# Two of VectorE's sixteen second-norm dot products split between GpSimd (product) and ScalarE (sum)

**Profiler page.** The page is one execution under the profiler, slowest core; times in us unless marked ns, Lnnn a source line. Parts: engine busy times, 40 slices in busy tenths (PEclk is TensorE's granted clock), DMA queues, the critical chain, the costliest instruction groups (busy, mean ns, idle before and its releaser), DMA issues.

```text
span 376.8 us, 4419 instructions; the slowest of 8 cores (372.3 to 376.8 us)
## 1 busy us (share of the span) xinstructions
PE 276.7 (73%) x1466; PEld 171.2 (45%) x1466; DVE 242.7 (64%) x569; ACT 147.1 (39%) x372; POOL 103.0 (27%) x106
## 2 busy tenths in 40 slices
PE   6798989999999998971767656197563456665664
PEld 1556657567777666871745322053221332222222
DVE  2669988678999897591897345953438834333352
ACT  1533223599385712021376323242322532222223
POOL 2000000233594000065145644036422172240000
PEclk9999999999999999596788899869755585555556
DMA  7999999989999999999999999999999999999980
GB/s 180 290 347 327 323 331 293 326 228 320 302 326 337 299 287 344 334 312 317 342 342 318 338 337 330 325 329 335 331 336 337 338 324 333 330 339 320 337 300 32
DMA packets 21450, 117.54 MB, mean 312 GB/s; under 512 B 2482, under 2 KB 2482, under 8 KB 11954
## 3 DMA queue, kind: packets, MB, share of 16 engines
q0 software_dynamic: 9504, 67.11, 53.3%
q1 hardware_dynamic: 11778, 50.08, 41.7%
q10 hardware_dynamic: 146, 0.07, 0.1%
HBM read 117.00 MB, written 0.26 MB: 311 GB/s over the span
## 4 chain that ended last, share of the span: by engine, by line
DMA 35%; PE 26%; DVE 21%; ACT 6%; issue 4%; another core or an unknown queue 3%; POOL 3%; POOLq 0%; DVEq 0%; SPq 0%; ACTq 0%
DMA ring<-in_experts,expert 15%; DMA ring<-in_experts,half_row 8%; DMA ring_more<-in_experts,expert 7%; PE bank L1603 6%; DMA wa_raw<-in_w_a 3%; PE bank L1561 3%; DVE score L957 2%; DVE best L955 2%; PE bank L1242 2%; DMA x<-in_x 2%; DVE ada_raw L837 2%; PE bank L1244 2%; PE bank L1243 2%; PE bank L1543 2%
## 5 line engine op out<-in xcount | busy, mean ns | idle before, releaser
L1603 PE MATMUL bank<-ring,diag 128*64 128x256 f32 x352 | 66.0, 516 | 44.6 <-ACT diag L806 37.7
L1211 DVE CUSTOM_DVE_ANT_0 dot_junk<-ring,h_tok 128x1024 f32<-128x1024 f32 x44 | 53.1, 1224 | 53.8 <-DMA ring<-in_experts,expert 51.9
L558 POOL DMA_INDIRECT ring<-in_experts,expert x42 | 49.1, 1168 | 95.0 <-PE bank L1603 47.6
L1603 PEld LDWEIGHTS bank<-ring,diag 128*64 128x64 f32 x352 | 34.4, 180 | 78.9 <-issue 75.8
L1603 PE MATMUL bank<-ring_more,diag 128*64 128x256 f32 x160 | 35.6, 575 | 27.2 <-ACT diag L806 27.2
L802 ACT ACTIVATE gelu<-dots 128x1 f32<-128x1 f32 x64 | 12.8, 200 | 86.6 <-DVE dots L1211 82.2
L1211 DVE CUSTOM_DVE_ANT_0 dot_junk<-ring_more,h_tok 128x1024 f32<-128x1024 f32 x20 | 24.3, 1227 | 25.6 <-DMA ring_more<-in_experts,expert 25.2
L1603 PEld LDWEIGHTS bank<-ring_more,diag 128*64 128x64 f32 x160 | 17.4, 201 | 45.9 <-issue 44.5
L558 POOL DMA_INDIRECT ring_more<-in_experts,expert x20 | 20.4, 1019 | 45.1 <-PE bank L1603 34.8
L523 POOL TENSOR_TENSOR wv_lo<-wv_raw,wv_hi 128x512 fp32r<-128x512 f32 x5 | 6.3, 1280 | 77.2 <-ACT wv_hi L609 68.8
L806 ACT ACTIVATE diag<-half_sum,coef 128x64 f32<-128x64 f32 x64 | 22.2, 348 | 13.2 <-PE bank L1603 10.6
(11 more groups left out here) (294 smaller groups left out, 504.8 us busy)
## 6 DMA issues: line engine op xcount, KB each, us to landing
ada_raw<-in_ada SPq DMA_DIRECT2D x16, 512.0 KB, 14.8
wa_raw<-in_w_a SPq DMA_DIRECT2D x8, 896.0 KB, 11.0
ada_early<-in_ada SPq DMA_DIRECT2D x12, 512.0 KB, 13.7
wqo_raw<-in_w_qo SPq DMA_DIRECT2D x8, 512.0 KB, 9.3
wout<-in_wout SPq DMA_DIRECT2D x4, 1024.0 KB, 11.7
wq<-in_wq SPq DMA_DIRECT2D x4, 1024.0 KB, 12.6
wg<-in_g SPq DMA_DIRECT2D x4, 1024.0 KB
ada_wide<-in_ada SPq DMA_DIRECT2D x3, 1024.0 KB, 12.0
```

The costliest lines, as they stand in the source:

```text
L558: pool.indirect_dma_start(out=ring_slot(n), out_offset=None, in_=experts, in_offset=bass.IndirectOffsetOnAxis(ap=expert[:, pair, k:k + 1], ...
L1211: V.tensor_tensor_reduce(out=dot_junk[:, n % 2, :], in0=ring_slot(n)[:, 0:D], in1=h2_tok[:, :], scale=1.0, scalar=0.0, op0=ALU.mult, op1=A ...
L1603: ins = mm(y_bank[k][below(half), 0:D // 4], diag[:, n % 2, :], v[:, c], start=(n == 0), stop=(n == SLOTS - 1))
```

**Timings so far.**

- time, median of 3 runs: 376.25 us (375.36 to 389.57)
- the profiled execution: its own time: 378.8 us
- its span on the slowest core (core 3): 376.8 us (the eight cores: 372.3 to 376.8)
- busy share: PE, DVE, ACT, POOL: 73%, 64%, 39%, 27%
- bytes read from HBM per core, mean rate: 117.00 MB, 311 GB/s
- mean granted TensorE clock, core 3: 0.816
- costliest VectorE group: 44 expert dot products: 53.1 us busy, 1224 ns each

**Task.**

```python
ada = silu(c) @ w_ada + b_ada                       # 1024 -> 6 * 1024
sh1, sc1, g1, sh2, sc2, g2 = split(ada, 6)
h = rmsnorm(x, norm1_g) * (1 + sc1) + sh1
...                                                 # mixing: mLSTM and sparse attention -> y
x = x + g1 * (y @ w_out)
h2 = rmsnorm(x, norm2_g) * (1 + sc2) + sh2          # sh2: the shift that the change is about
x = x + g2 * peer(h2)                               # 8 heads, top 16 of 128 x 128 product keys each
out = rmsnorm(x, final_g)
```

**Patch.** The products of sums 24 and 25 are done by GpSimd, in place, in a stretch where it has nothing else to do, and ScalarE sums each by a Copy with an accumulated output, between its copy of the sc2 row and its copies of the projection. VectorE's sum 26 stands where 24 stood, and it has two sums ahead of the second half of `cat` (before: three) and three behind it (before: four). Part 2 of `wq` is loaded once ScalarE's two sums are done, part 3 after VectorE's sum 27, in this order.

```diff
-            for p in range(2, PAIRS):
-                sp.wait_ge(S("ada_used"), ADA_DVE + 2 * (p - 1))
-                sp.dma_start(wq[:, p, :, :], wq_in[p]).then_inc(S(f"xq_in{p}"), 16)
+            sp.wait_ge(S("block_sum"), 2)
+            sp.dma_start(wq[:, 2, :, :], wq_in[2]).then_inc(S("xq_in2"), 16)
+            sp.wait_ge(S("ada_used"), ADA_DVE + 2)
+            sp.dma_start(wq[:, 3, :, :], wq_in[3]).then_inc(S("xq_in3"), 16)
...
# GpSimd, behind the mask of decay, ahead of the gathers
+            for m in (KB, KB + 1):
+                block_full(pool, m)
+                pool.tensor_tensor(ada_block(m), ada_block(m), silu_bc[:, :], ALU.mult).then_inc(S("block_scaled"), 1)
...
# ScalarE
             A(ada_row[:, :], ada_bank[:, 0:2 * P], ACT.Copy).then_inc(S("ada_row"), 1)
+            for m in (KB, KB + 1):
+                act.wait_ge(S("block_scaled"), m - KB + 1)
+                n = ADA_DVE + m - KB
+                A(ada_block(m), ada_block(m), ACT.Copy, accum_out=ada_acc[:, n:n + 1]).then_inc(S("block_sum"), 1)
             for k, c in enumerate(quarters):
                 act.wait_ge(S("proj_done"), k + 2)
...
# VectorE
-            ada_sum(24)
+            ada_sum(26)
             dve.wait_ge(S("o_dot"), PAIRS)
...
-            for n in range(25, 28):
+            for n in range(27, 29):
                 ada_sum(n)
             dve.wait_ge(S("att_tr"), 1)
             V.tensor_tensor(cat[:, 4:8, :], by_tile(att_bank),
...
-            for n in range(28, 32):
+            for n in range(29, 32):
                 ada_sum(n)
-            dve.wait_ge(S("ada_used"), ADA_DVE + KB)
+            dve.wait_ge(S("ada_used"), ADA_DVE + KB - 2)
+            dve.wait_ge(S("block_sum"), 2)
             own.did(V.tensor_tensor(g1[:, :], ada_acc[:, ADA_G1:ADA_DVE], cols[:, C_G1:C_G1 + KB], ALU.add))
```

**Outcome.** The edit cost 0.97% of the run time.

The changed kernel takes 379.0 us (median of 4 runs, 377.83 to 379.80) against 375.81 us for the kernel before, run beside it. One of its four runs fell in a slower state (389.57 us); ratios compare fast runs alone, whose median is 375.36 us for the kernel before. The ratio is 1.0097 (95% interval 1.0076 to 1.0117): 3.6 us slower, inside the 2% band, clear of the noise, and outside the predicted range of 373.8 to 378.2. The profiled execution took 377.83 us with a span of 376.1 us on core 6, the slowest; a single profiled execution of the kernel before had 376.8 us on core 3, so the two spans alone don't show the loss.

The account below looks back on a forecast made before the run. The prediction took the kernel's DMA fetching to set the expert stage's pace. VectorE 1.3 to 1.8 us earlier, x2 1.1 us at most, 0.4 us counted in the end: 375.8 us, range 373.8 to 378.2.

Parts of the forecast that it names:

- The gain that was forecast: VectorE sums ahead of x2: two sums, 2.3 us, leave VectorE; x2 starts 1.1 us earlier at most, 0.4 us in the end.
- the third to a half that was counted: First gathers start 1 us earlier into DMA queues already full with the same bytes; a third to a half counts, 0.4 us.
- the size of GpSimd's hold: VectorE's sums beside GpSimd's two products, until about 135 us: stretched by 0.5 to 1 us in all.
- behind a backlog: no cost: Loads of wq: part 2 issued about 1 us later, part 3 as much earlier, behind a DMA backlog: no cost.
- DMA engines as the bound: Expert stage, 144 to 168 us: DMA engines busy eight to nine tenths in nearly every slice; fetching, not engines, sets the pace.
- strongest way to the other side: Norm of the heads stretched, projection late, or ScalarE's longer program shifts a pause; loads in worse order: 379 us.

**Why the prediction was wrong.**

The measured outcome is 379.0 us, by its ratio of 1.0097 some 3.6 us slower than the kernel before. The main cause is GpSimd's two products, which hold VectorE up, and behind it TensorE, its clock and the load of part 1 of wq: with the products left out and all the rest of the change kept, the kernel took 375.06 us, by its ratio of 0.9963 some 1.4 us less than the kernel before; put into the kernel before on their own, slightly shorter ones, they cost 1.7 us.

**The gain that was forecast.** The prediction took 2.3 us off VectorE, saw that x2 (the residual, which opens the second norm) would then wait for the turned projection, and put the most that the engines' chain could gain at 1.1 us and the time at 0.4 us less. Without GpSimd's products x2 began 12.7 to 13.1 us after hm (the normed heads) was made, on six of the cores, where the kernel before has 14.0 to 14.4: some 1.3 us less, near the forecast. The time fell by 1.4 us, more than the third to a half that was counted. This part held in direction. Why it came out larger is open: hm itself was 0.5 us earlier in that profile, and the first gather came 2.3 us earlier, as TensorE's clock fell to 0.50 around x2 on four cores of the kernel before and on none here.

**The step that failed: the size of GpSimd's hold.** The prediction said that VectorE's sums beside GpSimd would be stretched by 0.5 to 1 us in all. It took that from a subtraction that takes 1.40 us beside GpSimd, as a slowdown by a factor. Measured are 2.9 to 4.2 us on a core (median 3.4), the extra time of the two instructions that were held on each. It is a wait: a VectorE instruction with two SBUF inputs that meets a running product stands until the product is done. In the changed kernel a sum took 3.23 us in place of 1.22, a small product 2.56 in place of 0.42, and on another core two short instructions 3.55 in place of 0.62; a GpSimd product that waits for nothing is about 2.4 us long. GpSimd stands for VectorE too: a product that started beside a sum took up to 3.35 us. An instruction with one of its two inputs in PSUM kept its 0.69 us beside a product (core 7, at 125.66 us). The Trainium skill, page "SBUF — State Buffer", section "Who interferes with whom", has this as a rule: a VectorE instruction with two SBUF inputs and a GpSimd instruction that reads SBUF exclude each other, and the one that issues second stands until the first is done. By that rule, the trace agrees: the sum of 3.23 us ended 1.1 us after the product that it met. The place made it dear. It was the norm of the first heads, which TensorE waits for, and hm came 1.9 us later there (median).

**What the prediction left out: TensorE's clock.** It named no effect on the clock. TensorE waits for hm 3.4 to 4.2 us on seven of the cores (3.16 on the eighth) in place of 1.2, and behind the wait the granted clock is at 0.50, the lower of its two levels (1.2 of 2.4 GHz), until 139 to 143 us; the 16 products that follow take 3.0 to 3.5 us in place of 1.90. From the end of the instruction that makes hm to the issue of part 1 of wq the changed kernel needs 6.9 to 7.7 us. The kernel before needs 4.15 us on five cores, and 5.6 to 5.8 on the three (1, 4 and 5) that lose the clock at 132 to 138 us, behind a wait of only 1.2 us; so the wait's length alone doesn't settle when it falls. With TensorE kept busy through most of the wait by matmuls whose results go nowhere, the clock stayed at full, that way shrank to 4.15 us (4.31 on one core) and the kernel took 376.11 us (on another chip, ratio 1.0002 to the kernel before beside it), though hm was 1.2 us later still. With twice as many of them (30) the clock was full as well, but they outlasted the wait, the load left as late as in the changed kernel, and the time was 379.50 us. In ratios, the products cost 1.0097 - 0.9963 = 1.3% or 5.0 us. Of that, 3.6 us went away with the 15 fillers, which is as near as these runs come to the clock's part, and 1.4 us stayed, the forgone gain. The split is rough: between 132 and 144 us the fillers brought back (289 - 234) x 12 = 0.66 MB, worth 2.0 us at 335 GB/s and not 3.6. The Trainium skill, page "TensorE: Matmul & The Clock Gate", section "What's actually happening", names idle time of TensorE as what brings its clock from 2.4 to 1.2 GHz; the trace agrees, with 1.00 ahead of the wait and, on all eight cores, a fall to 0.50 in its last 2.5 us or within 1 us behind it.

**The step "behind a backlog: no cost".** The prediction looked at the order of wq parts 2 and 3, which indeed showed no cost with GpSimd's products left out, and not at part 1, which is issued once the sc2 products are done and left at 136 us in the kernel before. The backlog there was too short for a load 4.5 us late: the DMA rows it went by began at 144 us, 8 us behind the place. Between 132 and 144 us the mean rate over the cores falls from 318 to 234 GB/s, which is 84 x 12 us = 1.0 MB, or 3.0 us at the expert stage's 335 GB/s. Delaying this load by 5.6 us in the kernel before, and with it parts 2 and 3, which are issued behind it, with no engine late and x2 at its old time, gave 379.90 us (ratio 1.0106). So the cause runs from GpSimd's hold over TensorE's wait and its clock to late loads and empty DMA engines. The runs showed the products to be needed for the loss, and enough for 1.7 us of it by themselves; the fall of the clock to be needed; and the late loads to be enough.

**DMA engines as the bound** fits the runs, and it is why the loss is not forgiven later: the bytes are the same, and from 150 us on the engines of both kernels move them at about the same 335 GB/s. The same premise was then used for too much comfort: a late start is free only while the queues hold work. With four extra sums ahead of the residual and every load on time, the first gather came 9.3 us later, the engines moved nothing from 164 to 168 us on core 6, and the time was 383.87 us (ratio 1.0174). In the changed kernel itself x2 is 3.7 us later and the first gather only 2.1, as the fall of the clock behind x2, which four cores of the kernel before have, is gone there: the clock that was lost at 133 us was full from 144 to 168 us.

The prediction's own strongest way to the other side, a norm of the heads so late that the loads come in a worse order, was priced at 379 us, which is what was measured; it had been left outside the range. It had the first link right. The last one was another: what cost the time was not a worse order but a late load, and the clock between them was not named, so that the figure matches is in part luck.

What stays open: how the 3.6 us divide between the links, and why the kernel with 15 fillers was 1 us faster than its missing bytes allow. A filler for TensorE in the kernel before, which loses its clock between 148 and 158 us on four cores, might gain there too; that was not tried, so what the filler gives back is known for the changed kernel alone.

**What to carry to other kernels.**

Before giving GpSimd elementwise work that reads SBUF, look at which VectorE instructions with two SBUF inputs can meet it, and price each meeting at the GpSimd instruction's remaining length, not as a slowdown (and GpSimd's own at what is left of VectorE's); an idle GpSimd is free only where VectorE has slack or reads one input. Then follow the latest of them to the next engine: see how long TensorE's idle time becomes, what is first behind it at the lower clock, and which load waits for that. In a kernel whose DMA engines are the bound, ask of every delayed instruction whether a transfer waits for it and how much the queues still hold at that moment.

**What the runs showed of the hardware.**

- GpSimd's float32 product of two SBUF tiles of 128 x 1024 took 2.4 us (the pair 4.80 at 128.24 us on core 6); of a tile with itself, into another tile, 1.9 us (the pair 3.86 on core 6).
- VectorE instructions of 0.35 to 0.42 us that met a GpSimd product of 2.4 us took up to 2.6 us, and a GpSimd product that started beside a VectorE sum up to 3.35 us.
- A fp32 matmul of 128 x 128 was two instructions of 0.114 us in the trace at full clock, so fillers written as 30 took 6.86 us and as 15 took 3.51.
- A TensorE wait of 6.3 us was followed by half clock for over 10 us of unbroken work (core 6, 0.50 in the stretches from 156 to 164 us), while after the 4.1 us wait on core 6 of the changed kernel, which ended at 134.8 us, the clock was back at full by about 143 us: how long the low clock lasts differs much between places.
